# Norming the first mixer tile inside the first pass, and moving weight loads and casts to other queues and points

### What is the reference?

```python
x = x + 0.5 * rms_norm(swiglu(rms_norm(x, ln_ffn1_pre), w_ffn1_in, w_ffn1_out), ln_ffn1_post)
xn = rms_norm(x, ln_mix_pre)
q_swa, k_swa, v_swa, q_mem, x_rnn, g_rnn = split(xn @ w_in)
o = concat[sliding-window attention, attention on memory, h * gelu(g_rnn)] @ w_out   # h: linear recurrence over time
x = x + rms_norm(o, ln_mix_post)
x = x + 0.5 * rms_norm(swiglu(rms_norm(x, ln_ffn2_pre), w_ffn2_in, w_ffn2_out), ln_ffn2_post)
```

### Which lines change?

The four row blocks of the first mixer tile are loaded and normed (the nine "op" events with no tile before) at points of the first pass's output projection, in place of the start of pass 1; the stream that is laid over passes 1 to 13 is that much shorter. The first pass's row loads take four buffers in place of three. load_wi and load_wo are issued by ScalarE in place of SyncE, after the same matmuls. The 17 casts of the second feed-forward's weights were spread evenly over the points from pass 1 to pass 6; they now stand three to a pass, at up chunks 5, 9 and 13, and each waits for that chunk's matmul.

```diff
-FIRST_ROWS_AT = [("o", 4, 2), ("o", 5, 2)]
+FIRST_ROWS_AT = [("o", 3, 3), ("o", 4, 3), ("o", 6, 1), ("o", 7, 1)]
+FIRST_NORMS_AT = [("o", 5, 0), ("o", 5, 2), ("o", 6, 0), ("o", 6, 2), ("o", 7, 0), ("o", 7, 2), ("o", 8, 0), ("o", 8, 1), ("o", 8, 3)]
...
-    for s in range(2):
+    for s in range(4):
         put((0,) + FIRST_ROWS_AT[s], "load", ("pre", 1, MIX_ORDER[0], s))
+    for k in range(NOP):
+        put((0,) + FIRST_NORMS_AT[k], "op", None, MIX_ORDER[0], k)
...
-        stream += [("op", prev, t, k) for k in range(NOP)]
+        if idx:
+            stream += [("op", prev, t, k) for k in range(NOP)]
...
-                if k % 2 == 0 and 1 <= k // 2 + 1 < subs(t) and (prev is not None or k):
+                if k % 2 == 0 and 1 <= k // 2 + 1 < subs(t) and prev is not None:
                     out.append(("pre", 1, t, k // 2 + 1))
...
-                    xs_order.append((job, out_subs(PTS[n][0]).index((job[2], job[3])) % 3))
+                    xs_order.append((job, out_subs(PTS[n][0]).index((job[2], job[3])) % (4 if PTS[n][0] == 0 else 3)))
...
     def act_program(act):
+        def load_wi(t, what, key):
+            what.wait_ge(act, key)
+            for i in range(2):
+                mi_scr[i].wait_ge(act, "in")
+                wmix_in[i].then_inc(act.dma_start(out=wmix[:, i * 4096:(i + 1) * 4096], in_=scr_mi[i]), ("in", t), 16)
+
+        def load_wo(t, what, key):
+            what.wait_ge(act, key)
+            for i in range(2):
+                mo_scr[i].wait_ge(act, "in")
+                wmix_in[i].then_inc(act.dma_start(out=wmix[:, i * 4096:(i + 1) * 4096], in_=scr_mo[i]), ("out", t), 16)
...
+            if k == 8 and prev is not None and t is not None:
+                load_wi(t, out_mm, ("post", 1, prev, subs(prev) - 1))
...
         def unit(t, n):
+            if n == 1:
+                load_wo(t, proj_mm, (("g", 1), t))
...
+                load_wo(SMP, s_mm, ("p", 2))
...
             main(p, kind, a, b)
+            if (p, kind, a, b) == (0, "o", 6, 3):
+                load_wi(MIX_ORDER[0], proj_mm, ("mem", 2))
...
     def pool_program(pool):
-        first = [n for n, pt in enumerate(PTS) if pt[0] == 1 and pt[1] == "g" and pt[3] == 4][0]
-        end = [n for n, pt in enumerate(PTS) if pt[0] == 6 and pt[1] == "g" and pt[3] == 10][0]
         for k in range(NPIECE):
-            cast_points.setdefault(first + (end - first) * k // NPIECE, []).append(k)
+            cast_points[1 + k // 3, "u", 0, (5, 9, 13)[k % 3]] = k
...
-            if n in cast_points:
-                for k in cast_points[n]:
-                    scr_in[1][k].then_inc(pool.dma_start(out=scr_ff[1][k], in_=w_ff[1][k]), "st", 16)
+            if (p, kind, a, b) in cast_points:
+                k = cast_points[p, kind, a, b]
+                up_mm.wait_ge(pool, (p, a, b))
+                scr_in[1][k].then_inc(pool.dma_start(out=scr_ff[1][k], in_=w_ff[1][k]), "st", 16)
...
     def sp_program(sp):
-            if k == 8 and prev is not None and t is not None:
-                load_wi(t, out_mm, ("post", 1, prev, subs(prev) - 1))
...
-            if n == 1:
-                load_wo(t, proj_mm, (("g", 1), t))
...
-            elif k == 3:
-                load_wo(SMP, s_mm, ("p", 2))
...
-            if (p, kind, a, b) == (0, "o", 6, 2):
-                load_wi(MIX_ORDER[0], proj_mm, ("mem", 2))
```

### Where does the old version spend its time?

One profiled execution on the slowest core, in us unless ns is written; L12 is line 12 of the kernel. 1 busy time (PEld: TensorE's weight loads), 2 busy tenths in 40 slices (PEclk: granted clock), 3 DMA queues, 4 the chain that ended last, 5 costly groups with the idle time before them and its releaser, 6 DMA issues.

```text
span 2566.2 us, 39959 instructions; the slowest of 8 cores (2531.4 to 2566.2 us)
## 1 busy us (share of the span) xinstructions
PE 2397.6 (93%) x13678; PEld 1112.2 (43%) x13678; DVE 1217.6 (47%) x2151; ACT 1018.3 (40%) x2161; POOL 196.7 (8%) x476
## 2 busy tenths in 40 slices
PE   5999869999999799899979999999999999999998
PEld 2444324444444344444434444444444444444443
DVE  3433233654565166436534436435654753754342
ACT  3231113562463165335513337426543652742111
POOL 1001000001002000100010100100010010000000
PEclk9999979999999899999989999999999999999999
DMA  7978894596866656855589655564664555656551
GB/s 160 219 203 170 227 266 171 119 296 194 227 210 182 205 195 162 271 196 208 190 203 275 216 206 180 178 222 167 226 243 140 208 197 211 207 170 233 186 179 66
DMA packets 94212, 512.17 MB, mean 200 GB/s; under 512 B 14160, under 2 KB 14576, under 8 KB 53632
## 3 DMA queue, kind: packets, MB, share of 16 engines
q1 hardware_dynamic: 86048, 460.70, 51.9%
q0 software_dynamic: 7248, 47.32, 12.1%
q10 hardware_dynamic: 720, 1.61, 0.3%
HBM read 487.80 MB, written 93.20 MB: 226 GB/s over the span
## 4 chain that ended last, share of the span: by engine, by line
PE 76%; DMA 14%; ACT 3%; DVE 3%; issue 2%; SPq 1%; POOL 0%; DVEq 0%; ACTq 0%; POOLq 0%
PE ps L639 39%; PE ps L682 19%; PE ps L763 6%; PE ps L741 4%; DMA x_mid<-xsb 3%; DMA xsb<-x_mid 2%; DMA ring<-scr_ff 2%; DMA ring<-w_ff 2%; PE psT L801 1%; PE psT L621 1%; DMA wmix<-scr_mi 1%; DMA arena<-swa_kT 1%; DMA xsb<-mem_prompt 1%; PE ps L778 1%; PE ps L816 1%
## 5 line engine op out<-in xcount | busy, mean ns | idle before, releaser
L639 PE MATMUL ps<-xF,ring 128*128 128x512 bf16 x5280 | 1212.3, 382 | 31.5 <-DMA ring<-scr_ff 12.1
L639 PEld LDWEIGHTS ps<-xF,ring 128*128 128x128 bf16 x5280 | 504.0, 98 | 631.7 <-issue 71.8
L682 PE MATMUL ps<-ring,gT 128*128 128x512 bf16 x2640 | 605.3, 383 | 1.5 <-DMA ring<-scr_ff 1.4
L1283 DVE SCALAR_TENSOR_TENSOR tb<-tb,ps 128x512 f32<-128x512 f32 x352 | 240.8, 684 | 474.8 <-ACT tb L1026 474.2
L1026 ACT ACTIVATE tb<-ps 128x512 f32<-128x512 f32 x352 | 209.9, 597 | 569.1 <-PE ps L639 557.6
L682 PEld LDWEIGHTS ps<-ring,gT 128*128 128x128 bf16 x2640 | 253.4, 99 | 301.6 <-issue 20.1
L1288 DVE TENSOR_TENSOR gT<-tb,ps 128x512 bf16<-128x512 f32 x330 | 226.8, 687 | 190.3 <-PE ps L639 167.5
L1006 ACT ACTIVATE junk<-ps 128x1024 bf16<-128x1024 f32 (+1 forms) x99 | 101.3, 1023 | 382.9 <-PE ps L682 311.5
L1583 POOL TENSOR_SCALAR stat<-stat 128x1 f32<-128x1 f32 (+1 forms) x200 | 44.2, 221 | 2017.1 <-ACT junk L987 1077.4
L763 PE MATMUL ps<-xM,wmix 128*128 128x512 bf16 x704 | 167.9, 382 | 20.7 <-DMA wmix<-scr_mi 18.7
L1097 ACT ACTIVATE arena<-ps,ust 128x256 bf16<-128x256 f32 (+1 forms) x384 | 175.8, 468 | 25.1 <-DVE ust L1365 24.9
(11 more groups left out here) (193 smaller groups left out, 1598.3 us busy)
## 6 DMA issues: line engine op xcount, KB each, us to landing
ring<-scr_ff SPq DMA_DIRECT2D x238, 1024.0 KB, 7.8
xsb<-x_mid SPq DMA_DIRECT2D x96, 512.0 KB, 5.8
xsb<-x_prompt SPq DMA_DIRECT2D x64, 512.0 KB, 5.9
x_mid<-xsb SPq DMA_DIRECT2D x48, 512.0 KB, 8.1
wmix<-scr_mi SPq DMA_DIRECT2D x18, 1024.0 KB, 8.7
wmix<-scr_mo SPq DMA_DIRECT2D x18, 1024.0 KB, 9.5
ring<-w_ff POOLq DMA_DIRECT2D x17, 1024.0 KB, 14.7
scr_ff<-ring SPq DMA_DIRECT2D x17, 1024.0 KB, 12.7
```

What stands on the lines that cost most here:

```text
L639: m = pe.matmul(ps[:, k, :], lhsT=w[:, kc, c0:c0 + 128], rhs=x[:, kc, :], start=kc == 0, stop=kc == 7)
L682: m = pe.matmul(ps[0:pn, pk + half, :], lhsT=lt, rhs=out_piece(n)[:, fc % 4, half * 512:(half + 1) * 512], start=fc == 0, stop=fc == NFC - 1)
L1283: i = dve.scalar_tensor_tensor(out=t, in0=t, scalar=1.0, in1=ps[:, banks_at.get(("g",) + key, 0), :], op0=ALU.add, op1=ALU.mult)
```

### How long did it take before?

| what | value |
|---|---|
| three runs | 2575.38, 2745.38, 2741.49 us (median 2741.49) |
| the profiled execution's own time, and its span | 2567.78 us, 2566.2 us |
| spans of the 8 cores in it | 2531.4 to 2566.2 us, granted clock 0.979 to 0.985 |
| TensorE matmul busy | 2397.6 us (93%) |
| VectorE, ScalarE, GpSimd busy | 1217.6, 1018.3, 196.7 us (47%, 40%, 8%) |
| chain that ended last | TensorE 76%, DMA 14%, ScalarE 3%, VectorE 3% |
| DMA moved | 512.17 MB, mean 200 GB/s |

### What happened to the run time?

Run time went down by 1.5%.

The changed kernel took 2535.88 us (median of four runs, 2532.79 to 2541.87). The ratio to the kernel before is 0.9852, with a 95% interval of 0.9817 to 0.9887: 1.5% faster, some 38 us. The ratio compares these runs with before's 2574.15 and 2575.38 us.

A forecast was written before the change was run, and what follows sets the result against it. TensorE, busy 93% of its span, bounds the kernel; only its stalls and the lower clock can be won back. 18 + 4 + 17 + 5 = 44 us, less 8, leaves 36 from 2575.38: about 2539 us, range 2500 to 2578.

The forecast's parts named there:

- The first boundary: End of first pass: norming rows ahead of the weight burst removes the 18.2 us row-block wait; clock gives some 4 us.
- the weight wait: End of first pass: the 11.2 us wait for a feed-forward weight piece stays, since the pieces are freed no earlier.
- The start of pass 4: Around 831 us: most of TensorE's 18.7 us wait for mixer weights goes, counted as 17 us, plus 5 us for clock.
- my two reasons: Start of pass 4: ScalarE's queue avoids SyncE's store and ring loads; no cast is issued near that boundary; 17 us.
- 8 us set against the gain: Whole kernel: 8 us lost as mixer loads meet other pass boundaries, three casts stand close together, and ScalarE issues 36 transfers.

### Why the time came near the forecast though steps of it failed

**The main cause.** The change gains 38 us by taking waits of TensorE away, with its work unchanged. By the time that TensorE loses (a stretch less its matmuls, median of the cores) it is 34.6 us. The largest part, 16.6 us, lies at the start of pass 4: the wait for the mixer's input weights, 18.7 us before, is gone, and with it the lower clock around it. The next, 10.0 us, lies between the first pass and the second, where a wait of 11.2 us for a feed-forward weight piece is gone. The other 8.0 us are spread over the kernel. Most of it comes with the norms and the shift that they bring to the mixer's events: with these alone 31.6 us of lost time are won. With the norms moved alone, and the mixer's events left where they stood, the kernel's ratio is 0.9934, about 17 us (9.4 us by lost time); with everything else changed and the norms put back it is 0.9921, against 0.9852 for the whole.

**The first boundary: 18 us for the wait and 4 us for the clock, and the weight wait was to stay.** This step failed, though it has a gain. I said that the norm's rows, loaded ahead of the weight burst, would no longer be waited for. They are: 15.7 us, where it was 18.2, now among the first pass's output matmuls, since their store and load take 19.79 and 20.82 us there. The wait that went is the one I kept, 11.2 us for a weight piece. Moving the norms does not end that one: with the norms moved and the mixer's events left in place it is still 10.6 us on the slowest core; with the events shifted too it is gone, and with the mixer's weights on ScalarE's queue alone it is 3.0 us. The clock does not come back either: it is 0.79 from 280 to 320 us, around the wait's new place. Lost time around the boundary falls by 10 us and not 22. I had taken the burst of weight loads for the reason of the late rows; the way through DRAM, store and then load, is as slow some 40 us earlier, among other transfers. A cast had its part in it as well: with the casts alone at their new points, the rows at the start of pass 1 load in 29.21 us in place of 37.50, and the wait for them is 9.0 us.

**The start of pass 4: 17 us for the wait and 5 us for the clock, by the other queue and the absence of casts.** The wait is gone, the clock in that stretch is 1.00 in place of 0.79, and 16.6 us less are lost in the chunks of pass 4, where I counted 22. Of my two reasons the queue is the weaker: with the weight loads on ScalarE's queue alone 5.0 us of the wait stay, and the transfer takes 31.3 us to land, where it took 35.1, so it did not get out from behind the other loads as I had said. With the casts at their new points alone it lands in 14.2 us on SyncE's queue, and the wait is gone. A third reason I did not see. With the norms moved alone the mixer's stream is shorter, so the weights are asked for 27 us before the first chunk of pass 4 and not 11 us after it, and the wait is gone again; with the same norms but the mixer's events held at the points of the kernel before, it stays at 14.1 us. Each part alone takes away most of the same 18.7 us, so their gains don't add: alone they save 31.6, 17.0 and 12.2 us of lost time over the whole kernel (norms, casts, queue), together 34.6.

The Trainium skill, in "DMA: Bandwidth & Descriptors", section "Issuing engines are not separate DMA queues", says that transfers started by different engines run on the same 16 DMA engines and interleave, and that another issuer saves only the time of issuing. The trace agrees: 31.3 against 35.1 us to landing. What the queue did save is some 9 us in which SyncE, in the kernel before, had a row block's store to wait for ahead of this request.

**8 us set against the gain, for loads that meet other boundaries and for casts close together.** This term has the wrong sign. Such a wait came: 17.7 us in pass 2, on three cores, where VectorE waits before a residual add whose rows land late. It costs pass 2 as a whole 5.6 us in the median core, and it is the three cores that have it which set the time. But outside the first boundary and the chunks of pass 4 the kernel loses 8.0 us less, not more: I had not counted what the moved stream saves elsewhere, 6.6 us in pass 3 and 12 us in passes 6 and 7, against 7.5 us more in passes 8 and 9. So the forecast's 22 + 22 - 8 us came as 10.0 + 16.6 + 8.0 us of lost time. The forecast, 2539 us, was 3 us off by luck, because errors of opposite signs were added. None of the parts makes the wait in pass 2 alone: in the profiles of the norms with the shifted events, of the queue and of the casts, each alone, no core has a wait of 10 us there, nor in the whole change with the mixer's events held in place. It takes the shifted events together with the queue, the casts or both; which of these was not tried.

### What carries over to other kernels?

A wait that is moved ahead of one burst has to be priced against the transfers at its new place: here the row block's store and load took 40 us there, where the load behind the burst had taken 37.50. Where several parts of a change could each end the same wait, try each alone and hold the rest of the schedule in place; their gains don't add, and a shift of the schedule can hide in any of them. Here a second issuing queue let a transfer be asked for some 9 us sooner but took it 31.3 us to land, against 35.1; with the casts out of its way it landed in 14.2 us. And where a sum comes out right, check its terms: here three of them were off and made up for one another.

### What I had not expected of the hardware

Two casting transfers from DRAM to DRAM, 1 MB each as written, go with more than a doubling of the time in which a 1 MB weight load lands: 35.1 us with them, 14.2 us with only the casts moved away. And the granted clock falls in a lone stall: in the changed kernel TensorE stands idle from 566 to 584 us, and from 570 to 585 us the clock is 0.51, about the level of 1.2 GHz, where it is 1.00 (2.4 GHz) before and from 590 us on. So the stretch with the 17.7 us wait has a mean of 0.79, as the one with the 18.7 us wait of the kernel before had.
